# A top-4-of-32 mixture-of-experts encoder block: the down bias moved from closing products into the banks of the down sums

## The chip, the cores and the metric

The kernel runs on one core of a Trainium2 chip. The metric is device microseconds (us) of one execution, from the first instruction to the last. Before the change three runs took 1502.77, 1503.28 and 1503.3 us; the median is 1503.28.

## What is computed

One encoder layer over 512 tokens of width 1024: two attention mixers, a gated merge, an output projection, and then a mixture of experts, to which this change belongs. Its core in the reference:

```python
logits = h @ w_router + b_router            # 512 x 32
top_vals, top_idx = lax.top_k(logits, 4)    # four experts for each token
gate = softmax(top_vals)
# for each expert e, on the rows of the tokens that chose it:
gu = xb @ w_gate_up[e] + b_gate_up[e]       # 1024 -> 2 x 1024
y  = clamped_swiglu(gu) @ w_down[e] + b_down[e]
out[token] += gate * y
```

At the end the layer's rows get a last RMS norm. The down bias `b_down` (32 x 1024) thus reaches a token as the sum of gate times bias row over its four experts. Everything is float32; every large product is taken as three products of high and low parts (`mm_split`), so each weight chunk is first copied to a high part and then subtracted to a low part.

## The kernel before, in words

The attention part ends some 340 us into the execution. Then the router chooses experts, and from about 403 us on a loop takes one item after another, one expert with up to 128 rows (32 items here, the last by a code of its own). The engines have hand-written orders with semaphores between them, and the order in the code is the order of execution on each engine.

An item reads 12 weight chunks of 1 MB: chunks 0 to 3 are the gate half, 4 to 7 the up half, 8 to 11 the down matrix. SP loads them (`load_expert`, L347) as soon as TensorE has done with the buffer (`ex_used`), and loads the two bias rows of a later item with `load_rows` (L340). For each chunk ScalarE copies it to its high part (`ex_split_hi`, L925), VectorE subtracts to the low part (`ex_split_lo`, L1344), and TensorE multiplies (`weigh`, L1923).

The gate and up biases go in as seeds: GpSimd spreads a bias row to 128 partitions (`spread_gate` L628, `spread_up` L635, a PARTITION_BROADCAST), and ScalarE writes it into the PSUM banks before TensorE adds to them (`seed_gate` L1004 into banks 0 and 1, `seed_up` L1014 into banks 2 and 3). GpSimd also gathers the rows of an item that comes later (`gather`, L623) and adds an item's finished rows to the sums in memory (`scatter`, L668).

The down products begin a fresh sum in banks 4 and 5 (`product(8, hidT, 4, True, False)`, L1988). Bank 5 has a second user: five columns, `idx_ps`, into which `slots` (L1896) puts the token numbers and gates of an item that comes later. So TensorE waits for `y_ready` ahead of `slots` (L1973): ScalarE must have read the item's finished rows out of banks 4 and 5 (`rows_out`, L1052) and scaled them by the gate.

The down bias has no seed. A table of all 32 bias rows (`bd`, 128 KB) is loaded once, the gates are transposed once with 12 small products (`gateT`, L1936 to L1940) and copied by ScalarE (L1028), and after the last item TensorE adds gates times bias table for all tokens:

```python
for t in range(2):
    mm(ps[:, 2 * c + t, :], gateT[:, c * 128:(c + 1) * 128], bd[:, t * 512:(t + 1) * 512],
       start=True, stop=False)
```

Each of these 8 is run as two passes, 16 instructions at L2046. The last item's rows are not scattered but added in the same banks by `place_sum` (L1958); VectorE then adds the sums of the other items (`add_up`, L1558, `add_half`, L1565), ScalarE takes squares, VectorE scales (`finish`, L1573), and SP stores.

Of the kernel before, what the change touches and what calls it, by code (L numbers as in the profile page):

```python
# [35 lines left out]
def encoder_block(nc, x, g_mix, w_in, qa_norm, ka_norm, sink_b, w_branch_a, w_branch_b, w_out, g_ffn, w_router,  # L36
# [8 lines left out]
    with ctx:  # L45
# [66 lines left out]
        bd = at("b_down_rows", 104, [E, D])  # L112
        gateT = at("gate_T", 108, [E, SEQ])
# [21 lines left out]
        one = sb("one", [128, 1])  # L135
        passoff = sb("passoff", [128, 8])
# [157 lines left out]
        bd_in = sem("bd_in")  # L294
        gateT_ps = sem("gateT_ps")
        gateT_out = sem("gateT_out")
# [43 lines left out]
        def load_rows(sp, n, e):  # L340
# [67 lines left out]
        def _(sp):  # L408
# [49 lines left out]
            sp.dma_start(bd[:, :], b_down[0]).then_inc(bd_in, 16)  # L458
# [5 lines left out]
            load_rows(sp, 1, 1)  # L464
# [9 lines left out]
            load_rows(sp, 2, 2)  # L474
            with sp.Fori(1, last_item) as i:
# [6 lines left out]
                load_rows(sp, i + 2, (i + 2) % E)  # L482
# [24 lines left out]
        def _(pool):  # L507
# [11 lines left out]
            g.memset(one[:, :], 1.0)  # L519
            g.memset(feats[:, :, :, 1:2], 1.0).then_inc(pool_step, 1)  # L520
# [120 lines left out]

            pool.wait_ge(idx_ready, 2)
            gather(1)
            pool.wait_ge(gathered, 16)
            spread_gate(1)
            spread_up(1)
# [34 lines left out]
            for u in range(3):  # L681
                gather_ahead(lead + u, u)
                if u < 2:
                    spread_next(lead + u)
                scatter(lead + u, u)
# [6 lines left out]
        def _(act):  # L692
# [357 lines left out]
            act.sem_inc(y_ready, 1)  # L1050

# [16 lines left out]
            def act_last(i):  # L1068

                rows_out(i - 1, 12 * i + 6)  # L1070
                ex_split_hi(i, 8, False)
                ex_split_hi(i, 9, False)
                act.wait_ge(placeT_ps, 1)
                a.activation(placeT[:, :, :], ps[0:CAP, 6, :].rearrange("p (c n) -> p c n", n=128),
# [6 lines left out]
            def act_item(i, before=True):  # L1081
# [5 lines left out]
                seed_gate(i + 1)  # L1087
                ex_split_hi(i + 1, 2)
# [6 lines left out]
                index_parts(i + 3, bass.ds((i + 3) % 4, 1))  # L1095
                ex_split_hi(i, 10)
# [497 lines left out]
        def _(pe):  # L1594
# [273 lines left out]
            def unread(n, bank):  # L1868
                for _ in range(n):
                    mm(ps[:, bank, :], onesb[:, :], iota_all[:, 0:256].bitcast(BF16), start=True, stop=True)  # L1870
# [25 lines left out]
            def slots(n):  # L1896
# [4 lines left out]
                for c in range(NT):  # L1901
                    f = feats[:, c, n, :] if isinstance(n, int) else \
                        feats[:, c, bass.ds(n % E, 1), :].rearrange("p one f -> p (one f)")
                    last = mm(idx_ps, onehot[:, c, :], f, start=(c == 0), stop=(c == NT - 1))
# [18 lines left out]
            def weigh(at, c, h, src, bank, start, stop):  # L1923
# [3 lines left out]
                for k in range(2):  # L1927
                    for t in range(2):
                        last = mm_split(ps[0:CAP, bank + t, :], lambda p: src[:, p, 2 * q + k, :],
                                        lambda p: expert_w(c, h, p, k, t),  # L1930
                                        start=(start and k == 0), stop=(stop and k == 1), seeded=(bank < 4))
# [9 lines left out]
            slots(0)  # L1941
            unread(2, 2)
            for c in range(4):
# [4 lines left out]
                if c == 2:  # L1948
                    pe.wait_ge(gateT_out, 1)
                    mm(ps[:, 3, :], onesb[:, :], iota_all[:, 0:256].bitcast(BF16), start=True,  # L1950
                       stop=True).then_inc(bits_set, 1)
# [140 lines left out]
```

## Time and profile before

| what | value |
|---|---|
| runs | 1502.77, 1503.28, 1503.3 us |
| span of the profiled execution, which is its own time | 1502.8 us |
| PE (TensorE matmul) busy | 1488.5 us, 99% |
| DVE (VectorE) busy | 1306.4 us, 87% |
| ACT (ScalarE) busy | 1151.6 us, 77% |
| POOL (GpSimd) busy | 430.4 us, 29% |
| granted TensorE clock, mean | 0.998 |
| moved by DMA | 456.90 MB |

"Busy" is the time in which an engine runs instructions other than waits, branches and the issue of DMAs. The chain of waits goes back from the last instruction to whatever released it; the rows "idle before" tell what an engine waited for. Times in a timeline count from the start of the span. PEld is the load of weights into TensorE, which runs beside the matmuls.

### The profile page before, as it was taken

To read this page: it belongs to the slowest core of one execution; us is meant where nothing else is said; L and a number is where in the kernel's file an instruction comes from. 1 tells how busy PE (TensorE), PEld (TensorE's weight loads), DVE (VectorE), ACT (ScalarE), POOL (GpSimd) and SP (SyncE) were. 2 spreads that over 40 slices of the span, in tenths; PEclk is the share of its full clock that TensorE was granted. 3 is DMA by queue.
4 is the path that set the end of the run, shared out by engine and by line. 5 is a ranking of instruction groups with operands and counts; after the bars stand their busy time and mean duration, and the time that the engine had idled before them with its cause. 6 is when DMAs were issued, how large, how long until landed. Compare 5 with 4: busy or idle time off the path is not lost.

```text
span 1502.8 us, 21761 instructions
## 1 busy us (share of the span) xinstructions
PE 1488.5 (99%) x7236; PEld 1231.2 (82%) x7236; DVE 1306.4 (87%) x1028; ACT 1151.6 (77%) x1261; POOL 430.4 (29%) x213
## 2 busy tenths in 40 slices
PE   8999999999999999999999999999999999999998
PEld 6888789888788888888888888888888888888885
DVE  5477588665999999999999999999999999999996
ACT  6355588244988888888888888888888888878883
POOL 1002245400313333332233222333323333222220
PEclk9999999999999999999999999999999999999999
DMA  7330001535999999999999999999999999999973
GB/s 260 114 113 28 1 1 58 213 141 206 406 380 381 378 378 382 381 374 375 386 376 380 377 383 369 382 375 380 379 371 378 376 383 378 373 361 389 375 289 133
DMA packets 130514, 456.90 MB, mean 304 GB/s; under 512 B 13909, under 2 KB 14429, under 8 KB 130484
## 3 DMA queue, kind: packets, MB, share of 16 engines
q1 hardware_dynamic: 118852, 435.19, 75.9%
q0 software_dynamic: 9216, 16.24, 4.5%
q10 hardware_dynamic: 2416, 5.07, 0.9%
q8 instruction: 18, 0.29, 0.1%
q14 instruction: 12, 0.10, 0.0%
HBM read 451.25 MB, written 22.54 MB: 315 GB/s over the span
## 4 chain that ended last, share of the span: by engine, by line
PE 94%; DVE 2%; ACT 2%; DMA 1%; issue 1%; SPq 0%; DVEq 0%; ACTq 0%
PE ps L1600 27%; PE ps L1602 27%; PE ps L1601 27%; PE ps L1911 2%; PE ps L1919 2%; PE ps L1658 1%; DMA chunk<-in_w_gate_up 1%; PE ps L1701 1%; PE ps L1702 1%; DVE chunk_lo L1348 1%; PE ps L2046 1%; PE ps L1643 0%; PE ps L1831 0%; SPq L348 0%; ACT probs L809 0%
## 5 line engine op out<-in xcount | busy, mean ns | idle before, releaser
L1348 DVE TENSOR_TENSOR chunk_lo<-chunk,chunk_hi 128x2048 fp32r<-128x2048 f32 x384 | 861.6, 2294 | 1.7 <-ACT chunk_hi L904 1.3
L929 ACT ACTIVATE chunk_hi<-chunk 128x2048 fp32r<-128x2048 f32 x378 | 719.4, 1912 | 80.0 <-PE ps L1602 62.8
L1600 PE MATMUL ps<-chunk_hi,XT 128*128 128x512 f32 x1024 | 404.7, 395 | 0.6 <-DVE XT L1451 0.6
L1602 PE MATMUL ps<-chunk_hi,XT 128*128 128x512 f32 x1024 | 399.1, 390 | 0.0
L1601 PE MATMUL ps<-chunk_lo,XT 128*128 128x512 f32 x1024 | 399.0, 390 | 0.0
L672 POOL DMA_INDIRECT sum_rows<-y,idx x31 | 133.8, 4318 | 472.7 <-ACT y L1059 366.1
L1602 PEld LDWEIGHTS ps<-chunk_hi,XT 128*128 128x128 f32 x1024 | 192.2, 188 | 40.3
L1600 PEld LDWEIGHTS ps<-chunk_hi,XT 128*128 128x128 f32 x1024 | 192.4, 188 | 39.0 <-DVE chunk_lo L1348 1.0
L1601 PEld LDWEIGHTS ps<-chunk_lo,XT 128*128 128x128 f32 x1024 | 192.5, 188 | 38.1
L1600 PE MATMUL ps<-chunk_hi,hidT 128*128 128x512 f32 x512 | 199.3, 389 | 0.0
L1602 PE MATMUL ps<-chunk_hi,hidT 128*128 128x512 f32 x512 | 199.2, 389 | 0.0
L1601 PE MATMUL ps<-chunk_lo,hidT 128*128 128x512 f32 x512 | 199.2, 389 | 0.0
L633 POOL PARTITION_BROADCAST bias_all<-bias_rows x31 | 46.9, 1513 | 255.4 <-DMA xg<-h_rows,idx 208.7
L1601 PEld LDWEIGHTS ps<-chunk_lo,hidT 128*128 128x128 f32 x512 | 96.1, 188 | 19.9
L1602 PEld LDWEIGHTS ps<-chunk_hi,hidT 128*128 128x128 f32 x512 | 96.1, 188 | 19.9
L1600 PEld LDWEIGHTS ps<-chunk_hi,hidT 128*128 128x128 f32 x512 | 96.1, 188 | 19.9
L640 POOL PARTITION_BROADCAST bias_all<-bias_rows x31 | 101.5, 3275 | 2.2 <-issue 2.1
L1527 DVE TENSOR_SCALAR hid<-ps 128x1024 f32<-128x1024 f32 x31 | 37.9, 1224 | 47.8 <-PE ps L1602 47.7
L624 POOL DMA_INDIRECT xg<-h_rows,idx x33 | 65.7, 1990 | 33.5 <-ACT idx L988 20.6
L1156 DVE SCALAR_TENSOR_TENSOR split<-raw,gcol,split 128x512 fp32r<-128x512 f32 x56 | 40.8, 790 | 37.1 <-ACT split L709 37.1
L996 ACT ACTIVATE XT<-ps 128x512 fp32r<-128x512 f32 x64 | 38.1, 597 | 37.3 <-PE ps L1602 23.5
L1445 DVE TENSOR_TENSOR shared<-iota_all,shared 128x512 bf16 (+1 forms) x35 | 51.9, 1483 | 0.0
(288 smaller groups left out, 2005.5 us busy)
## 6 DMA issues: line engine op xcount, KB each, us to landing
chunk<-in_w_gate_up SPq DMA_DIRECT2D x256, 1024.0 KB, 11.6
chunk<-in_w_down SPq DMA_DIRECT2D x128, 1024.0 KB, 10.3
raw<-in_w_in SPq DMA_DIRECT2D x14, 1024.0 KB, 5.4
xs<-in_x SPq DMA_DIRECT2D x8, 512.0 KB, 6.2
w_out<-in_w_out SPq DMA_DIRECT2D x4, 1024.0 KB, 5.9
raw<-in_w_branch_a SPq DMA_DIRECT2D x2, 1024.0 KB, 5.3
raw<-in_w_branch_b SPq DMA_DIRECT2D x2, 1024.0 KB, 6.2
sum_rows<-xs ACTq DMA_DIRECT2D x4, 512.0 KB, 2.7
```

What stands on the lines that cost most here:

```text
L624: g.indirect_dma_start(out=xg, out_offset=None, in_=h2buf, in_offset=bass.IndirectOffsetOnAxis(ap=idx[:, col:col + 1], axis=0), bounds_che ...
L633: g.partition_broadcast(bias_all[:, 0, :], bias_rows[32:33, :]).then_inc(spread_g, 1)
L640: g.partition_broadcast(bias_all[:, 1, :], bias_rows[64:65, :]).then_inc(spread_u, 1)
L672: g.indirect_dma_start(out=acc, out_offset=bass.IndirectOffsetOnAxis(ap=idx[:, u:u + 1], axis=0), in_=ysb, in_offset=None, compute_op=ALU.add,
L929: a.activation(chunk_hi[hi_slot(c, nxt)][:, :], chunk[c][:, :], ACT.Copy).then_inc(ex_hi, 1)
L996: a.activation(XT[:, 0, 4 * half:4 * half + 4, :].rearrange("p k n -> p (k n)"), ps[:, 6 + half, 0:4 * CAP], ACT.Copy).then_inc(xt_hi, 1)
L1156: return v.scalar_tensor_tensor(out=split[:, n % NIN_SPLIT, 1, cols], in0=raw[:, n % NIN, cols], scalar=gcol[:, k:k + 1], in1=split[:, n % ...
L1348: v.tensor_tensor(chunk_lo[c][:, :], chunk[c][:, :], chunk_hi[hi_slot(c, nxt, first)][:, :].bitcast(F32), ALU.subtract).then_inc(ex_lo, 1)
L1445: v.tensor_tensor(onehot, iota_all[:, off].unsqueeze(1).to_broadcast([128, NT, CAP]), posx[:, :, bass.ds(e, 1)].to_broadcast([128, NT, CAP ...
L1600: mm(dst, lhsT(0), rhs(0), start=start, stop=False, skip_group_check=seeded)
L1601: mm(dst, lhsT(0), rhs(1), start=False, stop=False, skip_group_check=seeded)
L1602: return mm(dst, lhsT(1), rhs(0), start=False, stop=stop, skip_group_check=seeded)
```

## The change

The down bias becomes a third seed. `load_rows` loads one more row per item, the down bias of the item one earlier than that of the gate row. GpSimd gets `spread_down`, a third PARTITION_BROADCAST between the two others, into `bias_down`; it waits for `y_seeded` of the item before and ends with a wait for its own end. ScalarE gets `seed_down`, which copies `bias_down` into banks 4 and 5 once `index_parts` has read the five columns, and `clear_slots`, which writes zeros into these five columns after `seed_gate`. `slots` adds to these zeros, so TensorE's wait ahead of it is now for `slot_clear`, and the first down product adds to the seed, with a wait for `y_seeded`. The bias table, the transposed gates with their 12 products and their copy, and the 16 closing instructions go; three products whose results nobody reads stand ahead of the loop, one each in banks 3, 4 and 5 (that of bank 3 stood a little later before).

```diff
-        bd = at("b_down_rows", 104, [E, D])
-        gateT = at("gate_T", 108, [E, SEQ])
+        bias_down = at("bias_down", 108, [128, D])
...
+        def load_rows(sp, n, e, before):
...
             sp.dma_start(bias_rows[64:65, :], b_gate_up[0, bass.ds(e, 1), FF:2 * FF]).then_inc(row_u_in, 16)
+            sp.dma_start(bias_rows[96:97, :], b_down[0, bass.ds(before, 1), :]).then_inc(row_d_in, 16)
...
-            sp.dma_start(bd[:, :], b_down[0]).then_inc(bd_in, 16)
...
+            def spread_down(n):
+
+                pool.wait_ge(row_d_in, 16 * n + 16)
+                if not isinstance(n, int) or n:
+                    pool.wait_ge(y_seeded, n)
+                pool.sem_inc(pool_past, 1)
+                g.partition_broadcast(bias_down[:, :], bias_rows[96:97, :]).then_inc(spread_d, 1)
+                pool.wait_ge(spread_d, n + 1)
...
                 spread_gate(n + 2)
+                spread_down(n + 1)
                 spread_up(n + 2)
...
+            def seed_down(n):
+
+                act.wait_ge(spread_d, n + 1)
+                a.activation(ps[0:CAP, 4:6, :].rearrange("p t n -> p (t n)"), bias_down[:, :],
+                             ACT.Copy).then_inc(y_seeded, 1)
+
+            def clear_slots():
+
+                a.activation(idx_ps, blank[:, 0:5], ACT.Copy).then_inc(slot_clear, 1)
...
-            act.wait_ge(gateT_ps, 1)
-            a.activation(gateT[:, :], ps[0:E, 3, :], ACT.Copy).then_inc(gateT_out, 1)
...
                 ex_split_hi(i, 8, False)
+                act.wait_ge(y_ready, i + 1)
+                seed_down(i)
                 ex_split_hi(i, 9, False)
...
                 seed_gate(i + 1)
+                if before:
+                    act.wait_ge(y_ready, i + 1)
+                    clear_slots()
...
                 index_parts(i + 3, bass.ds((i + 3) % 4, 1))
+                seed_down(i)
                 ex_split_hi(i, 10)
...
-            for c in range(NT):
-                for part in range(2, 5):
-                    last = mm(ps[0:E, 3, c * 128:(c + 1) * 128], feats[:, c, :, part], identb[:, :],
-                              start=(part == 2), stop=(part == 4))
-            last.then_inc(gateT_ps, 1)
...
-                pe.wait_ge(y_ready, i + 1)
+                pe.wait_ge(slot_clear, i + 1)
                 slots(i + 3)
...
                 pe.wait_ge(hidT_lo, i + 1)
-                product(8, hidT, 4, True, False)
+                pe.wait_ge(y_seeded, i + 1)
+                product(8, hidT, 4, False)
...
-                for t in range(2):
-                    mm(ps[:, 2 * c + t, :], gateT[:, c * 128:(c + 1) * 128], bd[:, t * 512:(t + 1) * 512],
-                       start=True, stop=False)
```

GpSimd's order inside the loop, one item (L633 and L640 are the gate and up rows' broadcasts, L672 the scatter, L624 the gather; an "ISA" row without operands sets a register). Before:

```order
L630 ISA [waits gathered]
L633 ISA bias_all<-bias_rows 128x1024 [waits row_g_in,gate_seeded]
L640 ISA bias_all<-bias_rows 128x1024 [waits row_u_in,up_seeded]
L672 DMA sum_rows<-y,idx 512x1024 [waits y_ready,spread_g,spread_u]
L655 REGISTER_ALU
L624 DMA xg<-h_rows,idx 128x1024 [waits idx_ready,xt_ps]
```

And of the change:

```order
L633 ISA [waits gathered]
L636 ISA bias_all<-bias_rows 128x1024 [waits row_g_in,gate_seeded]
L651 ISA bias_down<-bias_rows 128x1024 [waits row_d_in,y_seeded]
L643 ISA bias_all<-bias_rows 128x1024 [waits up_seeded,spread_d,row_u_in]
L686 DMA sum_rows<-y,idx 512x1024 [waits y_ready,spread_g,spread_u]
L668 REGISTER_ALU
L627 DMA xg<-h_rows,idx 128x1024 [waits idx_ready,xt_ps]
```

The third broadcast stands between the two, and the one of the up row now waits for its end.

ScalarE's order in the loop from the copy of the finished rows `y` on; TensorE's `slots` waits on this place. Before:

```order
L1059 ACTIVATE y<-ps,gate_c 128x1024 [waits gate_ready,ex_used]
L1010 REGISTER_ALU [waits spread_g]
L1011 ACTIVATE ps<-bias_all 128x1024 [waits sig_done]
L928 REGISTER_ALU [waits expert_in2]
L929 ACTIVATE chunk_hi_139<-chunk_113 128x2048 [waits ex_used]
```

And of the change:

```order
L1086 ACTIVATE y<-ps,gate_c 128x1024 [waits gate_ready,ex_used]
L1027 REGISTER_ALU [waits spread_g]
L1028 ACTIVATE ps<-bias_all 128x1024 [waits sig_done]
L1049 ACTIVATE ps<-blank 128x5 [waits y_ready]
L945 REGISTER_ALU [waits expert_in2]
L946 ACTIVATE chunk_hi_139<-chunk_113 128x2048 [waits ex_used]
```

`slots` used to be released by the first row; now by the fourth, behind the gate seed.

TensorE's order at the very end, from the last down product on. Before:

```order
L1602 MATMUL ps<-chunk_hi_140,hidT 128x512
L2046 MATMUL ps<-b_down_rows,gate_T 128x512 x2
L1962 MATMUL ps<-y_hi,place_T 128x512
L1963 MATMUL ps<-y_lo,place_T 128x512
L1962 MATMUL ps<-y_hi,place_T 128x512
L1963 MATMUL ps<-y_lo,place_T 128x512
L2046 MATMUL ps<-b_down_rows,gate_T 128x512 x2
```

And of the change:

```order
L1636 MATMUL ps<-chunk_hi_140,hidT 128x512
L1994 MATMUL ps<-y_hi,place_T 128x512
L1995 MATMUL ps<-y_lo,place_T 128x512
L1994 MATMUL ps<-y_hi,place_T 128x512
L1995 MATMUL ps<-y_lo,place_T 128x512
L1994 MATMUL ps<-y_hi,place_T 128x512
```

The placing products now follow one another with nothing between.

## Rows read from the trace of the kernel before

**Rows 1.** Windows: us; busy of PE, PEld, DVE, ACT, POOL; clock; DMA share; GB/s.
```profile
403.50:1332.00 928.50, 928.50 (x4404) 770.32 (x4403) 882.15 (x483) 796.25 (x696) 300.51 (x108) 1.00 1.01 378
```

**Rows 2.** Chain of waits in the loop: start, us, what.
```profile
576.49 0.88 PE ps L1919 x8
...
611.09 0.87 PE ps L1919 x8
```

**Rows 3.** Waits from 438 to 1336 us: total us, times, longest us.
```profile
DVE hid L1527 <- PE ps L1602: 45.3, 26, 1.8
ACT hidT L1001 <- PE ps L1919: 22.8, 26, 0.9
```

**Rows 4.** Waits from 1330 to 1450 us, for weight chunks.
```profile
ACT chunk_hi L929 <- DMA chunk<-in_w_gate_up: 7.8, 13, 0.9
```

**Rows 5.** PE's closing part, timeline: start us, us, line, operation, tiles, count, [idle before].
```profile
1483.66 1.98 PE L2046 MATMUL ps<-b_down_rows,gate_T 32*128 32x512 f32 x4
1485.57 0.50 PE L1962 MATMUL ps<-y_hi,place_T 128*128 128x512 f32 x1
...
1495.86 0.40 PE L1963 MATMUL ps<-y_lo,place_T 128*128 128x512 f32 x1
```

**Rows 6.** DVE's closing part, timeline.
```profile
1484.48 1.41 DVE L1555 SCALAR_TENSOR_TENSOR y_lo<-ps,gate_c,y_hi 128x512 fp32r<-128x512 f32 x2 [5.41 <-ACT y_hi L1120]
1486.91 1.22 DVE L1562 TENSOR_TENSOR fin<-fin,ps 128x1024 f32<-128x1024 f32 x1 [1.01 <-PE ps L1963]
...
1494.26 1.29 DVE L1579 SCALAR_TENSOR_TENSOR fin<-fin,rstd,g_final_rows 128x1024 f32<-128x1024 f32 x1
1495.46 1.52 DVE L1571 TENSOR_TENSOR fin<-fin,ps 128x512 f32<-128x512 f32 x2
...
1498.48 1.42 DVE L1579 SCALAR_TENSOR_TENSOR fin<-fin,rstd,g_final_rows 128x512 f32<-128x512 f32 x2
```

**Rows 7.** GpSimd's broadcasts of the up row in three items, timeline.
```profile
441.25 1.30 POOL L640 PARTITION_BROADCAST bias_all<-bias_rows  x1 [2.10 <-issue]
...
475.85 3.44 POOL L640 PARTITION_BROADCAST bias_all<-bias_rows  x1
...
1380.07 1.70 POOL L640 PARTITION_BROADCAST bias_all<-bias_rows  x1
```

**Rows 8.** VectorE in the same items and in one more, timeline.
```profile
444.48 0.68 DVE L1445 TENSOR_TENSOR shared<-iota_all,shared 128x512 bf16 x1
...
478.04 1.65 DVE L1445 TENSOR_TENSOR shared<-iota_all,shared 128x512 bf16 x1
...
1380.53 18.66 DVE L1348 TENSOR_TENSOR chunk_lo<-chunk,chunk_hi 128x2048 fp32r<-128x2048 f32 x8
...
1416.65 17.70 DVE L1348 TENSOR_TENSOR chunk_lo<-chunk,chunk_hi 128x2048 fp32r<-128x2048 f32 x8
```

**Rows 9.** The gate seed and the next `slots` in an undisturbed item, timelines of ACT and PE.
```profile
873.68 1.02 ACT L1011 ACTIVATE ps<-bias_all 128x1024 f32<-128x1024 f32 x1
...
875.80 0.26 PE L1904 MATMUL ps<-feats,shared 128*128 x4
```

**Rows 10.** The same place in a late item, timelines of ACT and PE.
```profile
1357.48 1.92 ACT L929 ACTIVATE chunk_hi<-chunk 128x2048 fp32r<-128x2048 f32 x1 [0.64 <-DMA chunk<-in_w_gate_up]
1359.30 0.18 ACT L1055 ACTIVATE gate_c<-gates 128x1 f32 x1
1359.58 1.12 ACT L1059 ACTIVATE y<-ps,gate_c 128x1024 f32<-128x1024 f32 x1
...
1361.08 0.55 PE L1904 MATMUL ps<-feats,shared 128*128 x4 [0.41 <-ACT y L1059]
```

**Rows 11.** Ahead of the loop, timelines of PE and DVE.
```profile
372.26 0.86 PE L1938 MATMUL ps<-identb,feats 128*32 128x128 bf16 x12
...
384.04 13.03 DVE L1348 TENSOR_TENSOR chunk_lo<-chunk,chunk_hi 128x2048 fp32r<-128x2048 f32 x5 [1.01 <-ACT chunk_hi L904]
```

**Rows 12.** Windows, the last microseconds; columns as in rows 1.
```profile
1496.00:1498.00 2.00, 0.26 (x2) 0.00 (x0) 1.82 (x4) 1.75 (x6) 0.00 (x0) 0.63 0.66 262
```

More of the change, by code:

```diff
@@ L293, in encoder_block @@
         y_ready = sem("y_ready")
-        bd_in = sem("bd_in")
-        gateT_ps = sem("gateT_ps")
-        gateT_out = sem("gateT_out")
+        row_d_in = sem("row_d_in")
+        spread_d = sem("spread_d")
+        down_bits = sem("down_bits")
+        slot_clear = sem("slot_clear")
+        y_seeded = sem("y_seeded")
         place_ready = sem("place_ready")
@@ L1087, in act_item @@
                 seed_gate(i + 1)
+                if before:
+                    act.wait_ge(y_ready, i + 1)
+                    clear_slots()
                 ex_split_hi(i + 1, 2)
@@ L1869, in unread @@
                 for _ in range(n):
-                    mm(ps[:, bank, :], onesb[:, :], iota_all[:, 0:256].bitcast(BF16), start=True, stop=True)
+                    last = mm(ps[:, bank, :], onesb[:, :], iota_all[:, 0:256].bitcast(BF16), start=True, stop=True)
+                return last
             pe.wait_ge(iota_set, 1)
@@ L1894, in _, with slots @@
             first_rows(3).then_inc(xt_ps, 1)
-            def slots(n):
+            def slots(n, alone=False):
                 pe.wait_ge(onehot_ready, n + 1)
@@ L1903, in slots @@
                         feats[:, c, bass.ds(n % E, 1), :].rearrange("p one f -> p (one f)")
-                    last = mm(idx_ps, onehot[:, c, :], f, start=(c == 0), stop=(c == NT - 1))
+                    last = mm(idx_ps, onehot[:, c, :], f, start=(alone and c == 0), stop=(c == NT - 1),
+                              skip_group_check=not alone)
                 last.then_inc(idx_done, 1)
@@ L1921, in hidden_T, with weigh @@
                 last.then_inc(hidT_ps, 1)
-            def weigh(at, c, h, src, bank, start, stop):
+            def weigh(at, c, h, src, bank, stop):
                 pe.wait_ge(ex_lo, at + 1)
@@ L1930, in weigh @@
                                         lambda p: expert_w(c, h, p, k, t),
-                                        start=(start and k == 0), stop=(stop and k == 1), seeded=(bank < 4))
+                                        start=False, stop=(stop and k == 1), seeded=True)
                 return last
@@ L1935, in _ @@
             unread(1, 2)
-            for c in range(NT):
-                for part in range(2, 5):
-                    last = mm(ps[0:E, 3, c * 128:(c + 1) * 128], feats[:, c, :, part], identb[:, :],
-                              start=(part == 2), stop=(part == 4))
-            last.then_inc(gateT_ps, 1)
-            slots(0)
+            slots(0, True)
             unread(2, 2)
+            unread(1, 3).then_inc(bits_set, 1)
             for c in range(4):
@@ L1947, in _ @@
                     pe.wait_ge(gate_seeded, 1)
[L1948 to L1951, printed above, removed]
-                weigh(c, c, c, XT, 0, False, c == 3).then_inc(ex_used, 1)
+                weigh(c, c, c, XT, 0, c == 3).then_inc(ex_used, 1)
                 if c < 2:
-                    slots(c + 1)
+                    slots(c + 1, True)
                 if c == 2:
@@ L1957, in _ @@
                     last_item = pe.value_load(items_i[0:1, 1:2], min_val=E - 1, max_val=E * PASSES - 1)
+                    unread(1, 4)
+            pe.wait_ge(f5_ready, 3)
+            unread(1, 5).then_inc(down_bits, 1)
             def place_sum(c, t):
@@ L2001, in pe_last, with product @@
             def pe_last(i):
-                def product(c, src, bank, start, stop):
-                    weigh(order(i, c, False), c, hi_slot(c, False), src, bank, start, stop).then_inc(ex_used, 1)
+                def product(c, src, bank, stop):
+                    weigh(order(i, c, False), c, hi_slot(c, False), src, bank, stop).then_inc(ex_used, 1)
                 pe.wait_ge(up_seeded, i + 1)
@@ L2027, in pe_last @@
                         pe.sem_inc(xt_ps, 1)
-                pe.wait_ge(y_ready, i + 1)
+                pe.wait_ge(y_seeded, i + 1)
                 pe.wait_ge(hidT_lo, i + 1)
-                product(8, hidT, 4, True, False)
+                product(8, hidT, 4, False)
                 half_T(i, 1)
-                product(9, hidT, 4, False, False)
+                product(9, hidT, 4, False)
                 pe.wait_ge(hidT_lo, i + 2)
-                product(10, hidT, 4, False, False)
-                product(11, hidT, 4, False, True)
+                product(10, hidT, 4, False)
+                product(11, hidT, 4, True)
             with pe.Fori(0, last_item) as i:
```

51 lines of the change are left out of this document (27 added, 24 removed).

## Prediction

> **What bounds the kernel now.** I read the busy times of the windows first, then the chain of waits, then who waited for whom, and at last the timelines of three places: the end, one undisturbed item and one late item. In the 928.5 us that hold most of the loop TensorE is busy for all of it, VectorE for 882.15, ScalarE for 796.25, and the DMA engines carry 378 GB/s at a share of 1.01 [rows 1]. The chain runs there on TensorE alone; the same transpose returns after 34.60 us [rows 2], which is the period of an item. So in the loop an edit costs nothing unless it makes another engine slower than 34.60 us per item or makes TensorE wait. How much room the others have is in the waits: VectorE stands still once an item for TensorE's up products, 45.3 us in 26 items, **1.74 us each**; ScalarE has 22.8/26 = 0.88 us ahead of its copy of `hidT`, besides other gaps [rows 3]. The weight stream is the second bound. From 1330 us on ScalarE stands still 13 times for chunks of the gate and up weights [rows 4], and in one item this reaches TensorE, which idles 0.41 us ahead of `slots` [rows 10]. In the end part TensorE works through the bias products between the placing products [rows 5] while VectorE waits for it [rows 6].
>
> **The end.** What goes is 16 instructions at L2046, the first four of which take 1.98 us [rows 5]. Those four are free already: the low half of `y`, which the first placing product needs, is made at 1484.48 for 1.41 us, so the first sums can begin little earlier than now, and VectorE's first add stays at about 1486.9 [rows 6]. The later ones hold VectorE up. From that add to the end of the last scaling it takes 1498.48 + 1.42 - 1486.91 = 12.99 us. VectorE's own work there is three whole adds of 1.22, two half adds in 1.52, three whole scalings of 1.29 and two halves in 1.42, together 10.47 us [rows 6]. Four reciprocals and one wait for ScalarE's first square come to some 0.6 by my estimate, as the squares are otherwise ahead of it. Late next is thus VectorE, and the gain is 12.99 - 11.1 = **1.9 us**. The bounds: not under 1.4, and not over 12.99 - 10.47 = 2.5. All that TensorE spends in the later twelve instructions would be near 5.9 (three times the 1.98 at most), but VectorE's work does not allow it.
>
> **The third broadcast.** One broadcast by itself takes 1.30 us [rows 7]. What it costs VectorE depends on what stands beside it. In the item at 441 us it ran beside an operation that reads PSUM, and the compare that follows took 0.68 us; in the usual item it is held behind a subtraction (3.44 us in place of 1.30), and then the compare is held: 1.65 us, 0.97 more [rows 7, 8]. The new sequence happened once by chance: at 1380.07 a second broadcast came behind one that had just held the compare, and the eight subtractions after it took 18.66 us in place of 17.70, 0.96 more [rows 7, 8]. I take that value: the gate row's broadcast stays under the PSUM operation, the down row's takes the place that the up row's had, and the up row's now holds a subtraction. So VectorE loses **0.96 us more per item of its 1.74**; TensorE sees nothing. Lower bound 0 (all under PSUM operations), upper 1.93 (the gate row's holds it as well). GpSimd itself has room, 300.51 us busy of 928.5 [rows 1].
>
> The Trainium skill, "SBUF — State Buffer", section "SBUF: two separate sides", says that VectorE and GpSimd lock a shared port pair for a whole instruction, the loser being blocked fully, and that a VectorE operation with two SBUF inputs counts. The rows agree that the loser stands still and that a PSUM operation does not, but the price is 0.96 and not the whole 1.30.
>
> **ScalarE in the loop.** `seed_down` has the form of the gate seed, 1.02 us [rows 9], and stands ahead of a gap of 0.88 [rows 3]; instructions overlap by some 0.1, so `hidT` moves by 0.1 at most. `clear_slots` I price at 0.2 by the nearest tiny operation, 0.18 [rows 10]; ends 0.1 and 0.5. Both together, 1.2 us per item, lie in 928.5 - 796.25 = 132 us of idle time, 5 us per item [rows 1]. But TensorE's `slots` now waits behind the gate seed and the zeros. In an undisturbed item the seed ends at 874.70, the zeros at about 874.9, and `slots` begins at 875.80 [rows 9]; since a release takes 0.38 (1361.08 less 1360.70, [rows 10]), 0.5 us remain: no cost.
>
> **Late items.** There it does cost. The copy of the chunk begins as soon as it lands (1357.48), `y` ends at 1360.70, and `slots` at 1361.08 has waited for it [rows 10]. With seed and zeros between, `slots` is released about 0.95 + 0.2 = **1.15 us** later. It is paid once and not in each late item, since a TensorE that is 1.15 later waits less for later chunks. The bias table's load, 128 KB, at 378 GB/s [rows 1] some 0.3 us of the stream, goes; 32 rows of 4 KB take about that back in the course of the loop, but by the late items the stream is at most 0.3 earlier. I take **+0.9 us**; ends 0 (the stream is not late) and +1.5 (VectorE, 0.96 later, holds a down product too).
>
> **Ahead of the loop.** Twelve small products of 0.86 us go [rows 11], three unread ones are there in place of one, and ScalarE's copy of the gates goes: -0.4. VectorE is the bound from 384.04 on, 13.03 us for five subtractions [rows 11], so the third broadcast costs its 0.96 in full: together +0.6. But the loop meets the late chunks with TensorE waiting for them, so this is inside the wait: 0 in the sum, +0.6 if that cover is gone. SP issues one row more per item, between chunk loads; nothing waits for these rows for a long time: 0. The last item's `seed_down` lies ahead of ScalarE's wait for the transposed places: 0.
>
> **The sum** for the profiled execution, whose time is its span: 1502.8 - 1.9 + 0.9 = 1501.8. The median of the runs is 0.5 above it, so I forecast **1502.3 us**. About 0.2%, 3.0 us, is what a measurement of this kernel can tell from no change; so the forecast is "the same".
>
> **Rivals.**
> - *VectorE becomes the bound of the loop (slower).* Place: GpSimd's three broadcasts per item. If the gate row's misses the PSUM operation too, three hold VectorE, 3 x 0.97 = 2.91 in place of 0.97: 1.94 more against 1.74 of room, 0.20 per item. It decides as soon as VectorE's wait for the up products is zero. Over 28 items 5.6 us, 1502.3 + 5.6 = **1507.9**. For it: a late gather or a late bias row shifts the first broadcast. Against: in the usual item it lies right, and the room is counted over 26 items. By the skill's rule of the whole lock each would cost 1.30; then 3.90 - 0.97 - 1.74 = 1.19 per item, an estimate of 33 us, 1535. Chance 0.16 in all.
> - *The stream is not late this time (faster).* Then neither the 0.9 nor the present wait (0.41 at `slots` and under 1 us more) is paid: 1502.3 - 0.9 - 1.4 = 1500.0, or 1499.6 if the start gains too. For it: the waits of [rows 4] are short. Against: runs lie within 0.6 us, and the bytes stay. Chance 0.12.
> - *TensorE's clock falls in the end part.* TensorE now stands still for some 1.5 us ahead of the placing products. The clock was at 1.00 while it worked and at a mean of 0.63 in the two us in which it stopped [rows 12], the two levels being 2.4 and 1.2 GHz. At half the clock the placing products would take twice as long: an item's 34.60 us hold 144 products and 16 transposes [rows 2], so one product comes every 0.23, four of them make a block's sums in 0.9, and at half the clock in 1.8. VectorE's second add, due 1.2 after the first [rows 6], then waits some 0.5: **1502.8**. The Trainium skill, "TensorE: Matmul & The Clock Gate", section "Part 1: The HAM clock gate (the "warmup" mystery)", says that the throttled clock is the default and activity releases it; by that rule it may. Chance 0.12.
> - *The end gains nothing (the change doesn't do what it says):* the stores or the sums from memory set the end. Then 1504.2. Against: VectorE waits for TensorE at 1486.91 [rows 6]. Chance 0.05.
>
> **How the numbers follow.** The forecast has 0.55. Faster by over 0.2% (under 1500.3) is most of the second rival and a lower end of the first terms: 0.12. Slower by over 0.2% (over 1506.3) is most of the first rival and 0.04 of unseen waits: 0.18. The rest, 0.70, is the same. The range goes from 1500.0 to 1507.0: it takes in the ends of the terms and the near part of the slower rival.
>
> **What would show it.** Right: the compare at 1.65 us, and a subtraction some 0.96 longer in each item; VectorE's wait ahead of L1527's operation down from 1.74 to about 0.8; transposes still 34.60 apart; a `slots` behind the zeros in a late item; first add to last scaling in about 11 us. Wrong: a period above 34.60 in the undisturbed items, a wait of TensorE for `y_seeded` or `slot_clear` there, or an end part as long as before.

## The result, and the profile after

The changed kernel takes **1508.38 us** (median of 6 runs, 1505.67 to 1510.5) beside 1503.29 of the kernel before on the same chip: a ratio of 1.0032, interval [1.0022, 1.0041]. It is slower by 0.3%, where 1502.3 was forecast. Its profiled execution took 1506.19 us, with a span of 1504.4, so the trace shows one of the quicker runs. Beside the later experiments the kernel before took 1503.16 to 1503.36 us in the median.

Most of what was forecast is in the profile. In the windows of the stretch of [rows 1] (columns as there) GpSimd and ScalarE do more and TensorE is nearly always busy:

```profile
403.50:1332.00 928.50, 927.25 (x4387) 767.95 (x4386) 915.70 (x481) 822.24 (x748) 361.13 (x134) 1.00 1.00 377
```

The chain still returns to the same transpose after 34.59 us, as in [rows 2]:

```profile
439.17 0.88 PE ps L1955 x8
...
473.76 0.87 PE ps L1955 x8
```

At the end, VectorE's timeline shows two adds without a gap, where the second add used to wait for TensorE. From the first add to the end of the last scaling it is 1500.28 + 1.41 - 1490.65 = 11.04 us, in place of 12.99. The second add before, then the rows after:

```profile
1489.91 1.22 DVE L1562 TENSOR_TENSOR fin<-fin,ps 128x1024 f32<-128x1024 f32 x1 [1.78 <-PE ps L1963]
```

```profile
1490.65 2.35 DVE L1596 TENSOR_TENSOR fin<-fin,ps 128x1024 f32<-128x1024 f32 x2 [0.92 <-PE ps L1995]
...
1500.28 1.41 DVE L1613 SCALAR_TENSOR_TENSOR fin<-fin,rstd,g_final_rows 128x512 f32<-128x512 f32 x2
```

The loss begins to show in the waits from 438 to 1336 us. VectorE's room ahead of the clip fell to 11.9/26 = 0.46 us an item. What is new is the second row: ScalarE stands still 17 times for chunks of the weight stream (3 times, for 3.6 us, in the kernel before):

```profile
DVE hid L1561 <- PE ps L1636: 11.9, 14, 1.9
ACT chunk_hi L946 <- DMA chunk<-in_w_gate_up: 11.4, 17, 1.3
...
PE ps L1939 <- ACT ps L1049: 0.6, 1, 0.6
```

TensorE is reached at about 1223 us, four items earlier than in the kernel before, where `slots` waited at 1361 [rows 10]. In PE's timeline `slots` waits there for the cleared sums, and in the chain the next item lasts 1271.42 - 1236.14 = 35.28 us. All six items from there on take (1447.13 - 1236.14)/6 = 35.17 us each, 0.57 more than TensorE needs:

```profile
1223.60 0.59 PE L1939 MATMUL ps<-feats,shared 128*128 x4 [0.57 <-ACT ps L1049]
```

```profile
1236.14 0.87 PE ps L1955 x8
...
1271.42 0.87 PE ps L1955 x8
...
1447.13 0.87 PE ps L1955 x8
```

The page points the same way from the side of the transfers: a gate or up chunk lands 13.1 us after its issue in the median, 11.6 in the kernel before. (Alone this median proves little: in x6 below it is 12.8, and in the same stretch ScalarE waits for no chunk.) So the stream of weights, which the sum moved by 0.3 us at most, had become slower. Three theories stood at the start: **1**, the third broadcast delays VectorE in the first items (TensorE waits 0.44 us for a `chunk_lo` at 415.58), and a stream that is issued late never makes it up; **2**, the third row load of each item costs the stream; **3**, the broadcasts shift gather and scatter, and these the transfers.

### The profile page after: what moved, and what is told of

It is laid out like the page before. It is cut to its first block, busy times and chain, and to the rows that moved or that the text cites. A ratio compares the mean times of both kernels' runs of the same rounds, so it can differ in the third digit from the quotient of the medians.

```text
span 1504.4 us, 22002 instructions
## 1 busy us (share of the span) xinstructions
PE 1484.1 (99%) x7210; PEld 1229.8 (82%) x7210; DVE 1345.8 (89%) x1028; ACT 1185.9 (79%) x1323; POOL 496.6 (33%) x246
## 4 chain that ended last, share of the span: by engine, by line
PE 92%; DVE 3%; ACT 2%; issue 2%; DMA 1%; DVEq 0%; ACTq 0%; SPq 0%
PE ps L1634 27%; PE ps L1636 27%; PE ps L1635 27%; PE ps L1947 2%; PE ps L1955 2%; PE ps L1692 1%; DMA chunk<-in_w_gate_up 1%; DVE chunk_lo L1382 1%; PE ps L1735 1%; PE ps L1736 1%; PE ps L1677 0%; PE ps L1865 0%; PE ps L1939 0%; ACT probs L826 0%; PE ps L1709 0%
## 5 line engine op out<-in xcount | busy, mean ns | idle before, releaser
L1382 DVE TENSOR_TENSOR chunk_lo<-chunk,chunk_hi 128x2048 fp32r<-128x2048 f32 x384 | 900.9, 2397 | 1.1 <-ACT chunk_hi L921 0.7
L686 POOL DMA_INDIRECT sum_rows<-y,idx x31 | 117.9, 3804 | 388.7 <-ACT y L1086 388.7
L636 POOL PARTITION_BROADCAST bias_all<-bias_rows x31 | 62.6, 2019 | 255.1 <-DMA xg<-h_rows,idx 183.8
L651 POOL PARTITION_BROADCAST bias_down<-bias_rows x32 | 88.1, 2752 | 10.7 <-DMA bias_rows<-in_b_down 10.7
L627 POOL DMA_INDIRECT xg<-h_rows,idx x33 | 71.0, 2152 | 39.5 <-ACT idx L1005 20.2
L643 POOL PARTITION_BROADCAST bias_all<-bias_rows x31 | 75.1, 2422 | 7.0 <-POOL bias_down L651 7.0
## 6 DMA issues: line engine op xcount, KB each, us to landing
chunk<-in_w_gate_up SPq DMA_DIRECT2D x256, 1024.0 KB, 13.1
```

The source lines that it names most:

```text
L627: g.indirect_dma_start(out=xg, out_offset=None, in_=h2buf, in_offset=bass.IndirectOffsetOnAxis(ap=idx[:, col:col + 1], axis=0), bounds_che ...
L636: g.partition_broadcast(bias_all[:, 0, :], bias_rows[32:33, :]).then_inc(spread_g, 1)
L643: g.partition_broadcast(bias_all[:, 1, :], bias_rows[64:65, :]).then_inc(spread_u, 1)
L651: g.partition_broadcast(bias_down[:, :], bias_rows[96:97, :]).then_inc(spread_d, 1)
L686: g.indirect_dma_start(out=acc, out_offset=bass.IndirectOffsetOnAxis(ap=idx[:, u:u + 1], axis=0), in_=ysb, in_offset=None, compute_op=ALU.add,
L1382: v.tensor_tensor(chunk_lo[c][:, :], chunk[c][:, :], chunk_hi[hi_slot(c, nxt, first)][:, :].bitcast(F32), ALU.subtract).then_inc(ex_lo, 1)
```

## Experiments

Every ratio is to the kernel before, timed beside the run. A ratio need not be that of the two medians.

### One part alone, or all but one part

**x1, the third row alone in the kernel before**; GpSimd waits for its landing, and nothing reads it.

```diff
+            sp.dma_start(bias_rows[96:97, :], b_down[0, bass.ds(before, 1), :]).then_inc(row_d_in, 16)
```

> The kernel before with one part of the change alone: the third row of 4 KB is loaded for each item, behind the other two on SP's queue; nothing reads it (GpSimd only waits, ahead of the up broadcast, until the row of the item before has landed). Theory 1 (the third broadcast of the prologue and of the first item delays VectorE, TensorE frees the first buffers about 1 us later, and the weight stream never makes it up): the time stays that of the kernel before, within 1 us, and TensorE catches the stream at item 28. Theory 2 (the third row DMA of each item costs the weight stream some 0.08 us, 2.5 us over the loop): 1505.5 to 1509 us, and TensorE catches the stream three or four items earlier. Theory 3 (the three broadcasts together move the descriptors of gather and scatter, and through them the transfers): as the kernel before.

Measured: **1513.73 us** (5 runs), 1.0072 [1.0059, 1.0085]. One row of 4 KB an item costs 10 us, nearly twice the upper end of theory 2, with no broadcast and no seed. ScalarE waits for chunks for 24 us in the same stretch:

```profile
ACT chunk_hi L933 <- DMA chunk<-in_w_gate_up: 18.3, 24, 1.5
ACT chunk_hi L933 <- DMA chunk<-in_w_down: 6.0, 4, 2.3
```

**x2, the change with one broadcast in all**

```diff
-                g.partition_broadcast(bias_down[:, :], bias_rows[96:97, :]).then_inc(spread_d, 1)
+                if isinstance(n, int) and n == 0:
+                    g.partition_broadcast(bias_down[:, :], bias_rows[96:97, :]).then_inc(spread_d, 1)
+                else:
+                    pool.sem_inc(spread_d, 1)
```

> The changed kernel with the down bias broadcast for item 0 alone; for the other 31 items GpSimd only signals, so their sums start from the bias of expert 0 (rows are still loaded, seeds are still written). Theory 1: the broadcast of item 1, which lies beside the first item of the loop, is gone, so half or more of the loss goes: 1502 to 1505 us. Theory 2 (row DMAs): stays at 1506 to 1510. Theory 3 (broadcasts in all items): 1501.5 to 1503, the gain of the closing part less the late slots, with nothing lost in the stream.

Measured: 1511.12 (6 runs), 1.0045 [1.0030, 1.0060]. The loss stays without 31 of the 32 broadcasts, as only theory 2 has it. That it is above the changed kernel isn't settled: the intervals overlap.

**x3, the change with one row load in all**

```diff
-            sp.dma_start(bias_rows[96:97, :], b_down[0, bass.ds(before, 1), :]).then_inc(row_d_in, 16)
+            if isinstance(n, int) and n == 1:
+                sp.dma_start(bias_rows[96:97, :], b_down[0, bass.ds(before, 1), :]).then_inc(row_d_in, 16)
...
-                pool.wait_ge(row_d_in, 16 * n + 16)
+                pool.wait_ge(row_d_in, 16)
```

> The changed kernel with the down bias row loaded once, for item 0; the broadcasts of the other items spread that same row, so their sums start from the bias of expert 0. Theory 1 and theory 3: as the changed kernel, 1506 to 1510 us. Theory 2: 1502 to 1505.

Measured: **1501.57** (11 runs), 0.9989 [0.9981, 0.9998]. With all broadcasts and seeds, but a single row, the loss is gone; theories 1 and 3 had it stay, so theory 3 falls. That the time is near the forecast is in part luck: the forecast holds 0.9 us for late `slots`, and here `slots` waits for nothing.

**x4, the change without the first two broadcasts**

```diff
-                g.partition_broadcast(bias_down[:, :], bias_rows[96:97, :]).then_inc(spread_d, 1)
+                if isinstance(n, int) and n < 2:
+                    pool.sem_inc(spread_d, 1)
+                else:
+                    g.partition_broadcast(bias_down[:, :], bias_rows[96:97, :]).then_inc(spread_d, 1)
```

> The changed kernel without the first two down broadcasts, that of the stretch ahead of the loop and that of the loop's first item: the sums of items 0 and 1 start from sigmoid values in place of a bias (GpSimd's first four items and ScalarE's item 1 are written out ahead of their loops for it, with the same instructions). Theory 1: TensorE is no longer held in the first item (periods to 427 us as in the kernel before), the stream is as early as in the kernel before, and most of the loss goes: 1502 to 1504.5 us. Theory 2: stays at 1506 to 1510. Theory 3: at most 1 us better than the changed kernel.

Measured: 1507.5 (12 runs, 1503.61 to 1513.52), 1.0025 [1.0012, 1.0038]. TensorE no longer waits in the first items of its profile, and the time stays near that of the changed kernel. Theory 1 falls.

### How can 4 KB cost so much?

32 rows are 128 KB, at 378 GB/s some 0.3 us. The trace keeps 16 landing signals of each chunk, which I take for one of each DMA engine. If a row in one piece always goes to the same engine, that engine has a row more to carry between its sixteenths of the chunks, and the sixteenth signal should fall behind the fifteenth as the loop goes on. That is theory **E**; its rival **Q** says that any DMA on SP's queue costs. How far the sixteenth is behind the fifteenth, as medians over all chunks of the items, in us:

| kernel | items 2 to 7 | 8 to 15 | 16 to 25 |
|---|---|---|---|
| before without its two rows (x11) | 0.58 | 0.20 | 0.21 |
| before | 0.20 | 1.06 | 4.62 |
| before, a third row (x1) | 0.33 | 3.79 | 7.60 |
| before, 512 bytes of a third row (x9) | 0.33 | 1.27 | 3.14 |
| before, a third row in 16 pieces (x10) | 0.46 | 3.16 | 4.36 |
| the change | 0.55 | 2.69 | 6.06 |
| the change, row loaded once (x3) | 0.60 | 2.60 | 3.39 |
| the change, all rows divided, moved (x16) | 0.28 | 0.13 | 0.80 |

One engine falls behind wherever rows come in one piece, in the kernel before too, and only one: there the fifteenth signal is 0.47 behind the fourteenth in items 16 to 25. x10's 3.16 in the middle doesn't fit its time and stays unexplained; by items 16 to 25 it is as the kernel before. By my estimate from [rows 1] a row costs that engine 4 KB at 378/16 = 23.6 GB/s, 0.17 us, 5.5 us in 32 items: 16 times the price of a row that is shared by all. The packets in the traces bear this out: between 450 and 1300 us one of 4 KB on SP's queue takes 0.159 us in the median, one of 256 bytes 0.018, and a signal 0.009. The estimate is about half of the 10 us that x1 lost; where the rest of them comes from no run shows.

**x5 to x8, rows described as 16 pieces.** In x5 this is x1's third row, in x6 the kernel before's two rows, in x7 the change's three; in x8 ScalarE's zeros also go ahead of the gate seed.

```diff
+            return row.rearrange("p (a b) -> p a b", a=16)
...
-            sp.dma_start(bias_rows[96:97, :], b_down[0, bass.ds(before, 1), :]).then_inc(row_d_in, 16)
+            sp.dma_start(in_16(bias_rows[96:97, :]), in_16(b_down[0, bass.ds(before, 1), :])).then_inc(row_d_in, 16)
...
-                seed_gate(i + 1)
-                if before:
                     act.wait_ge(y_ready, i + 1)
                     clear_slots()
+                seed_gate(i + 1)
```

> The run of the third row alone again (kernel before, a third row loaded for each item that nothing reads), with one difference: that row is described as 16 pieces of 256 bytes in place of one of 4 KB. Theory E (a row of one piece is carried by one of the 16 DMA engines, the same each time, in the same ring as that engine's sixteenth of every weight chunk; a chunk counts as landed when its last sixteenth has; 0.18 us for each row in 34.9 us, which is one packet in 192): in 16 pieces the row costs a sixteenth of that or little more, and the time goes back to that of the kernel before, 1502.5 to 1505 us. Theory Q (any DMA more on SP's queue costs the stream that much, however it is divided): stays at 1510 to 1516.

> The kernel before with its own two rows of each item described as 16 pieces of 256 bytes each, nothing else changed. Theory E: the stream loses 0.36 us of work in each item on the engine that carries both rows, its pace falls from 34.9 to about 34.5 us and TensorE, at 34.6, is no longer caught at the end: 1498.5 to 1501.5 us. Theory Q: no change, 1503.4 within 1 us, or slower if 32 small pieces cost more than two large ones.

> The changed kernel with all three rows of each item described as 16 pieces of 256 bytes each. Theory E: the whole loss in the stream goes and that of the kernel before with it; what is left is the gain of the closing part and the late slots: 1498 to 1501 us, faster than both kernels. Theory Q: 1506 to 1510, as the changed kernel.

> The same, and ScalarE clears the slot sums ahead of the gate seed in place of behind it. If the late items still wait for the slots, 0.5 to 1 us less than the run without it: 1497 to 1500.5 us. If the stream no longer holds the late items, the slots wait for nothing there and both are the same within 0.5 us.

These did not test it: pieces that follow each other on both sides come out joined, and the trace shows rows of 4 KB. Read as repeats they agree: 1513.71 (5 runs) for x5 as for x1, 1503.19 (11) for x6 as for the kernel before, 1506.5 (11), 1.0019 [1.0009, 1.0029], for x7 as for the change. The zeros ahead of the seed, x8, gave 1508.76 (6), 1.0046 [1.0031, 1.0061]: the gain of up to 1 us isn't seen, and the run-to-run spread of 11 us would hide it.

**x9, the third row of x1 cut to 512 bytes in one piece; x10, all 4 KB in 16 pieces** placed 384 bytes apart in SBUF, so that nothing can be joined.

```diff
-            sp.dma_start(bias_rows[96:97, :], b_down[0, bass.ds(before, 1), :]).then_inc(row_d_in, 16)
+            sp.dma_start(bias_rows[96:97, 0:128], b_down[0, bass.ds(before, 1), 0:128]).then_inc(row_d_in, 16)
```

```diff
+        row_wide = at("row_wide", 104, [128, 16, 96])
...
+            sp.dma_start(row_wide[96:97, :, 0:64], b_down[0, bass.ds(before, 1), :].rearrange("p (a b) -> p a b", a=16)).then_inc(row_d_in, 16)
```

> The run of the third row alone again (kernel before, a third row for each item that nothing reads), but only the first 512 bytes of each row are loaded, still in one piece. Theory E (the row's bytes on one of the 16 DMA engines, between that engine's sixteenths of the weight chunks: one packet of 4 KB in 192 of an item): an eighth of the cost, 1503 to 1505.5 us. Theory Q (each DMA more on SP's queue costs the stream, whatever its size): 1510 to 1516 as with 4 KB.

> The same with all 4 KB of the third row, now really in 16 pieces of 256 bytes, by placing them 384 bytes apart in SBUF so that they cannot be joined again (the earlier attempt was joined into one piece of 4 KB: its trace has the same packets as the run that it repeats). Theory E: 1502.5 to 1505.5 us. Theory Q: 1510 to 1516.

Measured: 1503.56 (11 runs), 1.0008 [0.9998, 1.0018], and 1503.41 (11), 1.0003 [0.9992, 1.0013]. A DMA at the same place costs 10 us with 4 KB in one piece and nothing clear of the noise with 512 bytes, or with 4 KB divided. Q falls. How a row travels is seen in the count of packets: x10 has 32 x 30 = 960 more than x1 (15 pieces and 15 signals more a row), where the joined rows of x5 had one more in all. The transfers of x1, then of x10:

```profile
DMA packets 130578, 457.03 MB, mean 303 GB/s; under 512 B 13941, under 2 KB 14461, under 8 KB 130548
```

```profile
DMA packets 131538, 457.03 MB, mean 304 GB/s; under 512 B 14933, under 2 KB 15453, under 8 KB 131508
```

The Trainium skill, "DMA: Bandwidth & Descriptors", section "Why a DMA increments its semaphore by 16 and not by 1", says that a DMA runs on the largest number of engines, up to 16, that divides the slowest dimension above 1 of both sides as the instruction carries it, that a scalar gets one, and that on the hardware queues these are the lowest-numbered. If an undivided row counts as one element, by that rule every row here goes to the same engine. The trace agrees that such a row is one packet and one signal (x1 has 64 packets more than the kernel before, for 32 rows), and the times of x9 and x10 fit; which engine it is no trace here names.

**x11, the kernel before with its own two rows loaded once**

```diff
         def load_rows(sp, n, e):
+            if not isinstance(n, int) or n > 1:
+                return
```

> The kernel before with its own two bias rows loaded once, for item 1; the later items use that same row, so their gate and up sums start from the bias of expert 1. Theories E and Q: two row DMAs of each item are gone, so the stream's pace falls by 0.3 to 0.4 us an item and TensorE is not caught by item 31: 1499 to 1501.5 us. If only a third row costs (a limit of two in one place of the queue): 1503.4 within 1 us.

Measured: 1502.61 (11 runs), 0.9997 [0.9988, 1.0006]: 0.6 us by the medians, less than expected and not clear of the noise. Its stream is far ahead (9.3 us to landing in place of 11.6, and no wait of ScalarE for a chunk):

```profile
chunk<-in_w_gate_up SPq DMA_DIRECT2D x256, 1024.0 KB, 9.3
```

So the kernel before paid little for its two rows, though they put one engine 4.62 us behind. My reading is that they had used up what its buffers hold, and that the third row met a stream with nothing left; no run varied the buffers.

**x12, the change with each row as two DMAs of 8 pieces**, every second piece in each.

```diff
+        def load_row(sp, at, src, landed):
+            for b in range(2):
+                to, of = (r.rearrange("p (a b c) -> p a b c", a=8, b=2)[:, :, b, :] for r in (bias_rows[at:at + 1, :], src))
+                sp.dma_start(to, of).then_inc(landed, 16)
```

> The changed kernel with each row of 4 KB loaded by two DMAs of 8 pieces of 256 bytes (every second piece in each, so that they cannot be joined), six DMAs an item in place of three. Theory E: each of eight engines gets an eighth of every row in place of one engine all, so the stream gains some 0.45 us an item: 1498 to 1501.5 us, below both kernels. Theory Q: three DMAs more, so slower than the changed kernel: 1515 us or more.

Measured: 1509.01 (12 runs), 1.0031 [1.0019, 1.0043]: no gain, against theory E as it was put. Its sixteenth signal is no longer late (0.17, 0.42, 0.27 in the columns of the table), but SP issues such a DMA in some 0.73 us in place of 0.25, and six stand ahead of chunk 4. SP's timeline in an item at 870 us:

```profile
872.85 3.18 SPq L345 DMA_DIRECT2D bias_rows<-in_b_gate_up  x4
876.22 1.45 SPq L345 DMA_DIRECT2D bias_rows<-in_b_down  x2
877.91 18.36 SPq L356 DMA_DIRECT2D chunk<-in_w_gate_up  x8
```

Counted from the other chunks of the same item, chunk 4 is issued 3 us later than in the kernel before, from item 2 on; its stream is 5 us behind in that item and stays some 4 to 5 behind for most chunks. Besides, the work on the engines is spread and not gone: in items 16 to 25 the ninth signal of a chunk is 2.12 us after the eighth (0.18 in the change), and the last is 8.68 after the first (9.65). Eight engines that lag together fit two DMAs of 8 pieces that use the same eight. x12 alone can't tell how much of its loss is SP's time; x16 below can.

### In the changed kernel, with SP's time apart

**x13, the down row cut to 512 bytes from item 1 on**

```diff
-            sp.dma_start(bias_rows[96:97, :], b_down[0, bass.ds(before, 1), :]).then_inc(row_d_in, 16)
+            some = slice(0, FF) if isinstance(n, int) and n == 1 else slice(0, 128)
+            sp.dma_start(bias_rows[96:97, some], b_down[0, bass.ds(before, 1), some]).then_inc(row_d_in, 16)
```

> The changed kernel, where from item 1 on only the first 512 bytes of the down bias row are loaded, in one piece; the same DMAs in the same places (the other columns of the down sums start from the bias of expert 0). Theory E (bytes on one DMA engine): as with the down row loaded once, 1501 to 1503.5 us. Theory Q (each DMA on SP's queue costs, or SP's time to issue it): 1506 to 1510 as the changed kernel.

Measured: **1501.88** (11 runs), 0.9993 [0.9984, 1.0002]. E holds in the changed kernel: with the same three DMAs in the same places, 3.5 KB less on one engine give back 6.5 us (4.6 against x7, the change's repeat).

**x14 to x16, rows behind the chunks 8, 9 and 10**, where SP waits for TensorE: as they are (x14), the down row divided (x15), all three divided (x16, with x12's function also for the gate and up rows ahead of the loop).

```diff
                     load_expert(sp, c, i % E)
-                load_rows(sp, i + 2, (i + 2) % E, (i + 1) % E)
+                    if c == 8:
+                        sp.wait_ge(spread_g, i + 2)
+                        load_row(sp, 32, b_gate_up[0, bass.ds((i + 2) % E, 1), 0:FF], row_g_in)
+                    elif c == 9:
+                        sp.wait_ge(spread_u, i + 2)
+                        load_row(sp, 64, b_gate_up[0, bass.ds((i + 2) % E, 1), FF:2 * FF], row_u_in)
+                    elif c == 10:
+                        load_row(sp, 96, b_down[0, bass.ds((i + 1) % E, 1), :], row_d_in)
```

> The changed kernel with its three row loads, each still one piece of 4 KB, moved in SP's order: one behind each of the down chunks 8, 9 and 10, where SP waits for TensorE, in place of all three ahead of chunk 4. Theory E: the engine that carries the rows is as loaded as before, 1505.5 to 1510 us. If SP's time ahead of chunk 4 is what costs (theory P): 1501 to 1503.5.

> The same with the down row alone divided into two DMAs of 8 pieces of 256 bytes; gate and up rows still one piece each. Theory E: the one engine carries two rows and an eighth, as in the kernel before: 1501 to 1504 us. Theory P: as the run that only moves the rows.

> The same with all three rows divided so, two DMAs of each behind the chunks 8, 9 and 10. Theories E and P together (the run with six DMAs in one place lost by SP's 4.8 us ahead of chunk 4): no stream limit is left, the pace of the landings goes to TensorE's 34.6 us, and the time to that of the kernel before without row loads (1502.6) less the 1.9 of the closing part plus up to 1 us that TensorE loses in the first item: 1500.5 to 1502 us, below the kernel before. If divided rows cost by their number of pieces: 1505 us or more.

Measured, 11 runs each: x14 1504.37, 1.0019 [1.0009, 1.0028]; x15 1501.44, 0.9988 [0.9979, 0.9997]; **x16 1500.82** (1500.37 to 1502.15), 0.9984 [0.9975, 0.9993]. x15 differs from x14 in the division of the down row alone, and their intervals lie apart: that is theory E with nothing left out. x16 too leaves nothing of the change out and is below both kernels: 2.4 us under the kernel before, 7.6 under the change. In the loop it has the DMAs of x12 in other places, and it takes 8.2 us less, so for divided rows the place on SP counts. Its chunks land sooner, ScalarE has no wait for them, and SP's divided loads lie between two chunks:

```profile
chunk<-in_w_gate_up SPq DMA_DIRECT2D x256, 1024.0 KB, 10.4
```

```profile
897.47 0.37 SPq L357 DMA_DIRECT2D chunk<-in_w_down  x1
898.12 1.56 SPq L346 DMA_DIRECT2D bias_rows<-in_b_gate_up  x2
900.14 0.38 SPq L357 DMA_DIRECT2D chunk<-in_w_down  x1
```

In the waits of its PE one stands, in the first item, and none in the late ones:

```profile
PE ps L1647 <- DVE chunk_lo L1395: 0.7, 1, 0.7
```

x14 lies between what the two theories gave it. That moving undivided rows helps at all isn't shown: its ratio is 1.0019, as that of x7, the change's repeat, and beside the change no chunk was issued earlier against the others.

## Why the prediction was wrong, point by point

- **The step that failed** stands under "Late items": "32 rows of 4 KB take about that back in the course of the loop, but by the late items the stream is at most 0.3 earlier", and under "Ahead of the loop": "SP issues one row more per item, between chunk loads; nothing waits for these rows for a long time: 0." Nothing waits for the rows, but chunks of the same queue go with them. The bytes were priced at the rate of all engines; in one piece they lie on one. The row costs 6.8 us in the changed kernel (1508.38 - 1501.57, x3; 4.9 from x7, the change's repeat) and 10 in the kernel before (x1). With it undone the time is 1501.57, 0.7 from the forecast. A step after it failed with it: that the late stream "is paid once and not in each late item". TensorE was caught four items earlier, and then every item took 35.17 us in place of 34.60.
- **The end** was right: 11.1 us forecast, 11.04 measured, -1.9.
- **Time and span**: the sum takes the profiled execution's time for its span, 1502.8 us. In every run on record the time is 1.7 to 2.1 us longer than the span, so that execution took some 1504.5 by estimate, above the median and not 0.5 under it. The forecast doesn't hang on it, as 1503.28 - 1.9 + 0.9 gives the same 1502.3.
- **The third broadcast**: the mechanism was right, the size too small. VectorE lost 1.74 - 0.46 = 1.28 us an item, not 0.96, and the mean `chunk_lo` grew from 2294 to 2397 ns. The gate row's broadcast, which the sum left under the PSUM operation, takes over 2.5 us in 9 of the 26 items and is held there behind a subtraction. In such an item, at 890 us, it takes 2.81, the compare after it is held (1.65), and the next four subtractions take 10.82 in place of 4 x 17.70/8 = 8.85 [rows 8]: each of the other two broadcasts holds one. That is 1.97 more than before, about the prediction's upper bound (1.93) and its first rival's case. The period stayed, as 0.46 us were left in the mean.

```profile
892.72 2.81 POOL L636 PARTITION_BROADCAST bias_all<-bias_rows  x1 [9.03 <-DMA xg<-h_rows,idx]
895.40 1.70 POOL L651 PARTITION_BROADCAST bias_down<-bias_rows  x1
897.32 2.94 POOL L643 PARTITION_BROADCAST bias_all<-bias_rows  x1 [0.22 <-POOL bias_down L651]
```

```profile
894.29 1.65 DVE L1479 TENSOR_TENSOR shared<-iota_all,shared 128x512 bf16 x1
895.86 10.82 DVE L1382 TENSOR_TENSOR chunk_lo<-chunk,chunk_hi 128x2048 fp32r<-128x2048 f32 x4
```

- **Late items**: `slots` behind seed and zeros is there, 1364.02 - 1359.41 = 4.61 us after ScalarE's copy began, 3.60 in the kernel before (1361.08 - 1357.48, [rows 10]): +1.0 where 1.15 was forecast. It comes only while the stream is late; in x16 `slots` waits for nothing. It doesn't seem to be what made the late items longer: x8 has the zeros ahead of the seed and is no faster than the change.

```profile
1359.41 1.92 ACT L946 ACTIVATE chunk_hi<-chunk 128x2048 fp32r<-128x2048 f32 x1 [0.63 <-DMA chunk<-in_w_gate_up]
...
1362.53 1.02 ACT L1028 ACTIVATE ps<-bias_all 128x1024 f32<-128x1024 f32 x1
1363.47 0.17 ACT L1049 ACTIVATE ps<-blank 128x5 f32<-128x5 f32 x1
```

```profile
1364.02 0.56 PE L1939 MATMUL ps<-feats,shared 128*128 x4
```

- **Ahead of the loop** a loss of the size of the +0.6 is there: TensorE waits 0.44 us for a `chunk_lo` in the change, 0.7 in x16. It isn't the cause of the loss (x4).
- **The rivals**: the slower one named VectorE as the new bound and gave 1507.9, near the result by another mechanism; VectorE showed a wait there in only 14 of 26 items, but the period of the undisturbed ones stayed at 34.59. That its number is near is luck. The faster one, a stream that isn't late, gave 1500.0: x16 makes that state and reaches 1500.82. The clock did not fall: TensorE stood still for 1.66 us ahead of the placing products, and those then come 0.23 apart at a granted clock of 1.00:

```profile
1489.00:1493.00 4.00, 3.78 (x16) 2.85 (x16) 3.08 (x4) 2.46 (x4) 0.00 (x0) 1.00 0.00 0
```

## What to carry to other kernels

Price a small transfer by the engine that carries it, not by the mean rate: by the estimate above, one piece of 4 KB beside a saturated stream weighs on its engine as 64 KB in 16 parts would. Before adding a DMA to a queue, look at how late the last of a chunk's landing signals is against the one before it, and at whether anything already waits for the stream. And dividing a transfer has a price of its own in the time of the engine that issues it (x12 against x16), so put such loads where that engine waits.

## What was not expected of the hardware

- A row described in 16 pieces is joined into one if the pieces follow each other on both sides; apart in SBUF, or every second one, they stay divided.
- SP took 0.25 us to issue a row in one piece and some 0.73 for 8 pieces of 256 bytes.
- In the kernel before, two rows of 4 KB an item in one piece put a chunk's last landing signal 4.62 us behind the one before it by items 16 to 25; without them it was 0.21.
- Two DMAs of 8 pieces each left eight of a chunk's 16 landing signals 2.12 us behind the other eight (x12), as if eight engines carried all of the divided rows.
